# Depthwise convolution: VectorE stops twice in its chain of taps until GpSimd has split the weight tile that is due

**Profiler page.** One profiled execution on the slowest core, in us unless ns is written; L12 is line 12 of the kernel. 1 busy time (PEld: TensorE's weight loads), 2 busy tenths in 40 slices (PEclk: granted clock), 3 DMA queues, 4 the chain that ended last, 5 costly groups with the idle time before them and its releaser, 6 DMA issues.

```text
span 2820.7 us, 33645 instructions
## 1 busy us (share of the span) xinstructions
PE 2630.5 (93%) x12587; PEld 2130.0 (76%) x12587; DVE 1286.9 (46%) x1809; ACT 641.6 (23%) x1014; POOL 806.8 (29%) x450
## 2 busy tenths in 40 slices
PE   6997999999989999999999799997789999999997
PEld 4886657777768787878787688886568888888885
DVE  4786124434335344444446743555463333333336
ACT  4110224444332101111111411163340101011102
POOL 1236211100113424242323333301443333333331
PEclk9998999999989999999999899998889999999998
DMA  6621300000221222222222022102321111111112
GB/s 257 214 81 42 105 1 14 15 1 1 78 79 55 102 70 86 84 72 89 67 89 82 23 104 63 42 23 79 104 84 51 46 51 45 52 59 53 45 43 114
DMA packets 202036, 195.00 MB, mean 69 GB/s; under 512 B 19360, under 2 KB 180256, under 8 KB 201376
## 3 DMA queue, kind: packets, MB, share of 16 engines
q1 hardware_dynamic: 199824, 187.05, 20.8%
q10 hardware_dynamic: 2128, 6.82, 0.9%
HBM read 176.45 MB, written 16.81 MB: 69 GB/s over the span
## 4 chain that ended last, share of the span: by engine, by line
PE 77%; DVE 7%; DMA 5%; POOL 5%; issue 4%; ACT 2%; SPq 0%; ACTq 0%; POOLq 0%; DVEq 0%
PE ps_all L443 36%; PE ps_all L479 19%; PE ps_all L1964 4%; PE ps_all L1954 3%; PE ps_all L1977 3%; DMA b_w_raw<-mlp_w 3%; DVE b_ada_acc L1497 2%; PE ps_all L460 2%; PE ps_all L2142 1%; POOL b_dn_h L423 1%; PE ps_all L2128 1%; POOL b_up_h L408 1%; POOL b_dn_l L426 1%; PE ps_all L2153 1%; DMA b_xtok<-x 1%
## 5 line engine op out<-in xcount | busy, mean ns | idle before, releaser
L443 PE MATMUL ps_all<-b_hn_h,b_up_h 128*128 128x512 f32 (+1 forms) x1760 | 533.6, 387 | 20.5 <-POOL b_up_l L411 19.3
L443 PE MATMUL ps_all<-b_hn_h,b_up_l 128*128 128x512 f32 (+1 forms) x1760 | 531.1, 386 | 0.0
L443 PE MATMUL ps_all<-b_hn_l,b_up_h 128*128 128x512 f32 (+1 forms) x1760 | 531.1, 386 | 0.0
L408 POOL TENSOR_SCALAR b_up_h<-b_w_raw 128x1024 fp32r<-128x1024 f32 (+1 forms) x130 | 173.6, 1335 | 1127.8 <-PE ps_all L443 857.2
L443 PEld LDWEIGHTS ps_all<-b_hn_h,b_up_h 128*128 128x128 f32 x1760 | 326.1, 188 | 88.7 <-issue 21.1
L443 PEld LDWEIGHTS ps_all<-b_hn_h,b_up_l 128*128 128x128 f32 x1760 | 326.6, 188 | 67.0
L443 PEld LDWEIGHTS ps_all<-b_hn_l,b_up_h 128*128 128x128 f32 x1760 | 326.5, 188 | 67.0
L479 PE MATMUL ps_all<-b_hid_h,b_dn_h 128*128 128x512 f32 x800 | 315.5, 394 | 22.5 <-DVE b_xt L1517 19.4
L411 POOL TENSOR_TENSOR b_up_l<-b_w_raw,b_up_h 128x1024 fp32r<-128x1024 f32 (+1 forms) x130 | 316.5, 2435 | 10.8
L479 PE MATMUL ps_all<-b_hid_l,b_dn_h 128*128 128x512 f32 x800 | 311.6, 390 | 0.0
L479 PE MATMUL ps_all<-b_hid_h,b_dn_l 128*128 128x512 f32 x800 | 311.4, 389 | 0.0
(11 more groups left out here) (306 smaller groups left out, 3267.0 us busy)
## 6 DMA issues: line engine op xcount, KB each, us to landing
b_w_raw<-mlp_w SPq DMA_DIRECT2D x64, 512.0 KB, 4.9
b_ada_in<-w_ada SPq DMA_DIRECT2D x16, 1536.0 KB, 7.0
b_w_raw<-w_up SPq DMA_DIRECT2D x44, 512.0 KB, 3.8
b_w_raw<-w_in SPq DMA_DIRECT2D x38, 512.0 KB, 3.9
b_ada_in<-ada_w SPq DMA_DIRECT2D x8, 2048.0 KB, 8.0
b_w_raw<-w_down SPq DMA_DIRECT2D x22, 512.0 KB, 3.5
xt_spill<-b_xt SPq DMA_DIRECT2D x2, 4096.0 KB, 13.0
b_xt<-xt_spill SPq DMA_DIRECT2D x2, 4096.0 KB, 12.6
```

Source lines behind the costliest of these rows:

```text
L408: pool.tensor_scalar(up_h[:, slot, 0:n], w_raw[:, slot, 0:n], 0.0, 1.0, ALU.add, ALU.mult).then_inc(raw_split, 1)
L443: mm = pe.matmul(dst, w[:, slot, k * P:(k + 1) * P], x[:, k, c:c + width], start=(k == 0 and n == 0), stop=(k == kt - 1 and n == 2))
```

**Timings so far.**

- time, median of 3 runs: 2826.53 us
- the three runs: 2819.58, 2826.53, 2833.52 us
- span of the profiled execution: 2820.7 us (its own time was not recorded apart from the span)
- TensorE matmuls busy: 2630.5 us (93%)
- VectorE busy: 1286.9 us (46%)
- GpSimd busy: 806.8 us (29%)
- ScalarE busy: 641.6 us (23%)
- TensorE's share of the chain that ended last: 77%
- GpSimd's share of that chain: 5%
- TensorE idle before line 443, all units: 20.5 us, of which 19.3 until GpSimd's line 411

**Reference program.**

```python
# hn_lat: (1, 1024, 1024), hn_ctx: (1, 256, 1024), w_in: (1024, 2304), conv_dw_w: (31, 256)
kv = hn_ctx @ w_in[:, KV_START:]               # KV_START = 1280: keys and values of the context
uf, uc, q, k, v = split_heads(hn_lat @ w_in)   # uf: 256 columns, uc: 512, q, k, v: 512 each

def conv_module(u, dw_w, dw_b, ln_g, ln_b, pw_w, pw_b):
    a, gt = jnp.split(u, 2, axis=-1)
    v = a * jax.nn.sigmoid(gt)
    v = depthwise_conv(v, dw_w, width=31, padding=15) + dw_b      # 256 channels, 1024 positions
    v = jax.nn.silu(layer_norm(v, ln_g, ln_b))
    return v @ pw_w + pw_b
...
mix = jnp.concatenate([fourier_mix(uf, w_fourier), conv_module(uc, ...), neighbourhood_attention(q, k, v, ...)])
x = x + g1 * (mix @ w_out)
```

**Change tried.** Of the taps 11 to 30, VectorE ran one loop. It now runs three: taps 11 to 20, then a wait until the weight tile of unit `K0 + 4` is split; taps 21 to 24, then a wait until the tile of unit `K0 + 5` is split; and taps 25 to 30. The arithmetic and the order of the taps are unchanged.

```diff
             dve.wait_ge(sem("ada1_sum"), 8 + 2)
             dve.tensor_tensor(mod1[:, 16:48], PS[:, 7, 0:32], vec("ada_b", 16, 32), ALU.add).then_inc(sem("ada1_mod"), 1)
-            with dve.Fori(11, TAPS) as n:
-                tap(n)
+            for lo, hi, u in ((11, 21, K0 + 4), (21, 25, K0 + 5), (25, TAPS, None)):
+                with dve.Fori(lo, hi) as n:
+                    tap(n)
+                if u is not None:
+
+                    dve.wait_ge(up_full, u + 3)
             dve.wait_ge(sem("ada1_mod"), 1)
```

**Effect.** The edit saved 0.6% of the run time.

| | before | after |
|---|---|---|
| time, median of 7 runs each | 2826.73 us | 2809.37 us |
| lowest and highest | 2819.58 to 2838.69 us | 2806.13 to 2819.12 us |
| span of the profiled execution | 2820.7 us | 2804.3 us |
| TensorE stands before unit `K0 + 4` | 17.4 us | 0 |

The ratio is 0.994, with a 95% interval of 0.9921 to 0.996: the kernel became 17.4 us faster (by the interval, 11 to 22 us).

What follows compares the result with a forecast made beforehand. The prediction took TensorE to bound the stage except where a split weight tile is missing. Removing 17.4 us of standing and 1.7 us of a slower next pair, 19.1 us, was to give 2808 us, range 2799 to 2818.

Steps and rivals of the forecast that it cites:

- What bounds the stage: Convolution-tap stage: TensorE bounds it except where a split weight tile is missing; taps shut GpSimd out, costing 17.4 us.
- The sum: TensorE's path around unit K0 + 4: 17.4 us standing plus 1.7 us slower next pair, 19.1 us come off.
- The first stop: VectorE after 20 of 40 tap instructions: stops at 232.0 us for 3.5 us; tile ready near 235.5, before TensorE's 244.9.
- The second stop: VectorE eight instructions later, at 246.2 us: 3.5 us stop; split of K0 + 5 ends near 249.6, before 259.0.
- the split of `K0 + 6`: GpSimd during the last taps: may be shut out from 259 to 266 us, ready near 269.5, in time.
- The spare time: End of the taps: near 266 us, about 7 us later than before, but TensorE needs them only at 273.1.
- The strongest way to the other side: Trace caught a rare shut-out that timed executions mostly lack: little gained, time near 2825 us; no chance of its own given.
- The gain is kept behind the stage: Rest of the kernel after this stage: TensorE leads nearly everywhere, so the 19.1 us gain should be kept.

**Why the prediction was right.**

The main cause of the gain: VectorE's unbroken row of convolution taps held up GpSimd's `tensor_scalar` on one weight tile, that of unit `K0 + 4` (a unit is one 128-column weight tile times the activation), so that it took 28.66 us instead of 1.04, and TensorE stood 17.4 us for that tile. GpSimd's two instructions on a tile are called its split below, and a time given for a split is that of the first, this `tensor_scalar`, if nothing else is said. One stop of VectorE, 3.8 us long and behind tap 20, lets this one through 23.9 us earlier (4.76 for 28.66 us). The stop lies on VectorE, which had time; the wait it removes lay on TensorE, which had none.

- **What bounds the stage.** The forecast took TensorE's missing weight tile as the only gap in a stage that TensorE bounds, and the taps as its cause. Both are shown. With three loops and no stop the split took 28.67 us and the kernel 2829.9 us against 2829.3. With one short instruction put between taps 27 and 28 the split took 21.50 us and TensorE stood 11.1 us. With taps 18 to 30 left out and replaced by an equally unbroken row of `tensor_reduce` that read one tile from SBUF, the split took 1.06 us, TensorE did not stand, and the kernel took 2810.01 us in one execution. Nor is it what a tap writes: beside six unbroken `scalar_tensor_tensor` of the same shape with one input tile in SBUF and one in PSUM, later in the kernel before, GpSimd's two instructions took 1.06 and 2.40 us. The Trainium skill says, in "SBUF — State Buffer", "Who interferes with whom", that a VectorE instruction with two SBUF inputs contends with a GpSimd instruction that reads SBUF, since its second input comes through a read interface that both share, and that one with at most one input (outside some modes) doesn't. By these runs, the trace agrees: 28.7 us against 1.06 us for the same GpSimd instruction.
- **The sum.** It was 17.4 us of standing and 1.7 us of a slower pair of units after it, 19.1 us. The stage became 19.2 us shorter (105.5 to 86.3 us), and the time 17.4 us. The second term is the clock: at a mean granted clock of 0.61 over the wait and 0.88 behind it the pair took 29.94 us, and at a full 1.00 it now takes 28.15 (half of 56.31).
- **The first stop.** Forecast to begin at 232.0 us and last 3.5 us; it began at 233.6 us and lasted 3.76, in a profile in which the stage starts 1.3 us earlier, so it came 2.9 us late. The tap instructions had been taken at 1.34 us on average, although undisturbed ones cost 1.2 us each and those that GpSimd holds up 2.0 to 3.4, and four of the latter fall into these 20. The delay cost nothing: the tile was ready at 237.0 us and TensorE came to it at 243.6, so the whole stop stayed off TensorE's path, as said.
- **The second stop: the step that was mis-sized.** It was given 3.5 us, on the view that the split of the next unit, `K0 + 5`, would be shut out until VectorE stopped. That split got in behind the running tap instruction (1.76 us), the stop left no gap, and with the first stop alone the ratio was 0.9941 against 0.994 with both. In the same way the split of `K0 + 6` was said to be possibly shut out for 7 us and took 1.31. So the forecast had the one shut-out that the trace showed, and no rule for when the next would come; two that it allowed for did not. The taps end 2.5 us later than forecast, counted from the start of the stage (266 forecast, 267.2 measured, 1.3 of them for the earlier start), mostly because the first stop came late. The rest came out nearly right: the splits of `K0 + 5` and `K0 + 6` that got in between taps held VectorE up for 2.9 us each, not far from the 3.5 us of a stop. None of this touched the sum.
- **The spare time.** TensorE was said to need the taps 7 us after they end. It came to them 4.5 us after (267.24 to 271.74 us), enough.
- **The strongest way to the other side** was that the profiled execution had caught a rare shut-out. It fell: four profiles of kernels whose taps nothing interrupts once GpSimd has asked (the one before, the one with three loops and no stop, the one with taps moved by an instruction that ran earlier, and the one with a memset added on GpSimd) show it with 28.66 to 28.97 us, one profile of each. Their timed executions agree, with medians of 2827 to 2830 us.
- **"The gain is kept behind the stage"** holds in the medians: 17.4 us of 19.2. In a single profile it can't be read that closely. At the layer-norm sums the kernel after was 20.5 us ahead (1.3 us of them from before the change acts); at the end 16.4. About 3 of these 4.1 us went in the attention's second half, where nearly the same instructions took 58 us for 55, at a mean granted clock of 0.79 for 0.84. Before, and then after:

```profile
545.00:600.00 55.00, 48.61 (x270) 36.83 (x269) 18.34 (x67) 21.17 (x48) 9.60 (x10) 0.84 0.10 19
```

```profile
526.00:584.00 58.00, 51.44 (x266) 38.32 (x265) 18.34 (x67) 20.83 (x48) 9.60 (x10) 0.79 0.09 18
```

  It is not a cost of this change that the runs establish: the profile of the kernel with moved taps, which gained nothing in the stage, ended 4.5 us ahead of the one before, and that of the first stop alone lost 13 of its 20.6 us again, while its timed runs gave the full gain.

What stays open is why the split of `K0 + 4` is shut out and its neighbours are not. Neither the place within a tap at which GpSimd asks (with the taps moved it took 28.97 us) nor how long it has been idle (with a memset just before it, 28.74 us) decides it. In this stage of all the traces, splits that asked during at most the seventh VectorE instruction since GpSimd or a stop had last held VectorE up got in after that one, and those that asked during the eighth or ninth were shut out. The same splits also part by how long ago GpSimd had last read SBUF: at most 9.1 us for those that got in, 10.3 us and more for those that were shut out. Both were only observed, and no run tells them apart.

**What to carry to other kernels.**

Where GpSimd feeds TensorE and VectorE runs a long unbroken row of instructions with two SBUF inputs, compare the longest GpSimd instruction with the shortest of the same line and shape: 28.66 us against 1.04 is a shut-out. It is worth only the time for which TensorE stands behind it, here with 1.7 us more for the lower clock afterwards. VectorE should then pause, or run a short `tensor_reduce` with one SBUF input, soon after GpSimd asks; such an instruction 5.8 us too early did nothing, and one 20 us too late gave back only the remainder. The stop here came 3.8 us after GpSimd asked. Spend the pause only where VectorE has time to spare before its own result is due, and look which of the pauses does the work: here it was one of two.

**What the runs showed of the hardware that was not expected.**

- A GpSimd instruction in the way of two-input VectorE instructions does not always get its turn after the one that is running. In the kernel before, 23 tap instructions in a row began after the `tensor_scalar` of `K0 + 4` did, and it ended 0.9 us after the last of them had ended. The Trainium skill's "SBUF — State Buffer" says in its summary that the second one to issue blocks until the first finishes. The trace agrees for the splits that took 1.3 to 2.1 us; it does not for the one of 28.66 us, nor for its repetitions in the other kernels, and there the measurement decides.
- The other way round VectorE waits too. Line 1386 in the kernel before (durations in ns, min/median/max):

```profile
L1386 DVE SCALAR_TENSOR_TENSOR b_conv_acc<-b_vpad,b_vcol,b_conv_acc x60: 1268/1272/3426, 176.1 to 257.6; 128x1024 f32<-128x1024 f32 x60
```

  The 3.4 us are tap instructions behind GpSimd's `tensor_tensor` of 2.35 us, which takes 3.25 us among taps.
- A 0.4 us `tensor_reduce` with one SBUF input was enough to let a GpSimd instruction through that had been shut out for 20 us.
- One SBUF input is no safe mark by itself. Two `tensor_scalar` run just ahead of the taps, each of which reads one tile from SBUF and writes one. A split began during the first, which took 0.82 us; the second took 1.53 us. In the kernel before (durations in ns, min/median/max):

```profile
L1379 DVE TENSOR_SCALAR b_conv_acc<-b_vpad,b_vcol x2: 815/1174/1532, 173.9 to 174.6; 128x1024 f32<-128x1024 f32 x2
```

  That the split caused the difference is read from the overlap (its first instruction ran from 174.41 to 175.59 us) and its like in the kernel after, and was not tried.
